# RWKV-7 tile of a hybrid decoder step: the first products taken over two heads in turn, and the squares released by their own masks

### What is the reference?

```
def step(s, inp):
    r_t, w_t, k_t, v_t, kk_t, a_t = inp
    sa = jnp.einsum('nhvk,nhk->nhv', s, kk_t)
    s = (s * w_t[:, :, None, :] - sa[..., None] * (kk_t * a_t)[:, :, None, :]
         + v_t[..., None] * k_t[:, :, None, :])
    return s, jnp.einsum('nhvk,nhk->nhv', s, r_t)
```

### What does the change do?

Three edits, one on each engine.

PE: s1 now runs over the four groups b = 0..3 in the outer loop and over the heads in the innermost, so that consecutive products are of head 0 and head 1. It signals twice: after groups 0 and 1 of both heads (`s10`), and after groups 2 and 3 (`s11`). The second step is split: first the squares of both heads, each with a signal of its own (`sq0`, `sq1`), and behind them the products B'R and MT'V (`s20`, `s21`).

DVE: the masks A0, A1 and ET of both heads come first (`m10`, `m11`, each signalled by the drain that had stood ahead of G); MT, NT and G of both heads follow (`n10`, `n11`).

ACT: the copies A2 and A3 wait for `sq` instead of `s2`.

```diff
-    PER = ["turn"] + [f"{x}{h}" for x in ("s1", "s2", "s3", "s4", "s5", "s6", "s7", "s8")
+    PER = ["turn"] + [f"{x}{h}" for x in ("s1", "sq", "s2", "s3", "s4", "s5", "s6", "s7", "s8")
...
-    DVR = ["prod"] + [f"m1{h}" for h in range(2)] + [f"qx{h}" for h in range(2)]
+    DVR = ["prod"] + [f"{x}{h}" for x in ("m1", "n1", "qx") for h in range(2)]
...
         for h in range(2):
             m, b = mats[h], 4 * h
-            dve.wait_ge(r_pe, P_.at(f"s1{h}", i))
+            dve.wait_ge(r_pe, P_.at("s10", i))
             masked(m["A0"], b, "low16")
             masked(m["A1"], b + 1, "up16")
             masked(m["ET"], b + 1, "up32off")
+            dve.drain().then_inc(r_dve, 1)
+        for h in range(2):
+            m, b = mats[h], 4 * h
+            dve.wait_ge(r_pe, P_.at("s11", i))
             masked(m["MT"], b + 2, "up32")
             masked(m["NT"], b + 3, "up32incl")
-            dve.drain()
...
-        for s, pairs in (("s2", (("A2", 0), ("A3", 1))), ("s3", (("A0", 0), ("A1", 1))),
+        for s, pairs in (("sq", (("A2", 0), ("A3", 1))), ("s3", (("A0", 0), ("A1", 1))),
...
-        for h in range(2):
-            b = 4 * h
-            if h == 0:
-                pe.wait_ge(r_act, A_.at("tok", i))
-            four(b, lambda k: (head(stQ, h, k), head(stB, h, k)))
-            four(b + 1, lambda k: (head(stB, h, k), head(stQ, h, k)))
-            four(b + 2, lambda k: (head(stK, h, k), head(stQ, h, k)))
-            four(b + 3, lambda k: (head(stK, h, k), head(stR, h, k))).then_inc(r_pe, 1)
+        pe.wait_ge(r_act, A_.at("tok", i))
+        for b, lhs, rhs in ((0, stQ, stB), (1, stB, stQ), (2, stK, stQ), (3, stK, stR)):
+            for k in range(4):
+                for h in range(2):
+                    last = mm_(ps[:, 4 * h + b, k * P:k * P + P], head(lhs, h, k), head(rhs, h, k),
+                               start=True, stop=True)
+            if b % 2:
+                last.then_inc(r_pe, 1)
         for h in range(2):
             b = 4 * h
             pe.wait_ge(r_dve, D_.at(f"m1{h}", i))
-            A0, A1, MT = mat(h, "A0"), mat(h, "A1"), mat(h, "MT")
+            A0, A1 = mat(h, "A0"), mat(h, "A1")
             four(b, lambda k: (A1(k), A0(k)))
-            four(b + 1, lambda k: (A0(k), A1(k)))
+            four(b + 1, lambda k: (A0(k), A1(k))).then_inc(r_pe, 1)
+        for h in range(2):
+            b = 4 * h
+            pe.wait_ge(r_dve, D_.at(f"n1{h}", i))
+            MT = mat(h, "MT")
             four(b + 2, lambda k: (head(stB, h, k), head(stR, h, k)))
```

### Where does the old version spend its time?

One profiled execution on the slowest core, in us unless ns is written; L12 is line 12 of the kernel. 1 busy time (PEld: TensorE's weight loads), 2 busy tenths in 40 slices (PEclk: granted clock), 3 DMA queues, 4 the chain that ended last, 5 costly groups with the idle time before them and its releaser, 6 DMA issues.

```text
span 1965.7 us, 31838 instructions
## 1 busy us (share of the span) xinstructions
PE 1634.8 (83%) x12493; PEld 1458.5 (74%) x12493; DVE 764.2 (39%) x1378; ACT 436.1 (22%) x612; POOL 282.5 (14%) x148
## 2 busy tenths in 40 slices
PE   3894589597887876999894995886999999999994
PEld 1893344396876844999794994874999999999993
DVE  3446633534534533111005546413333423433343
ACT  2012222221111102433222112211213213222321
POOL 2002023000000001565552003330000000000000
PEclk8997788786876787999897996796999999999997
DMA  8345689302022031444333432130766676786772
GB/s 308 129 149 207 269 307 378 131 1 86 0 86 87 0 134 62 134 144 139 145 123 122 149 114 72 47 104 22 267 214 248 243 270 230 242 287 220 257 255 91
DMA packets 51834, 318.17 MB, mean 162 GB/s; under 512 B 6384, under 2 KB 6528, under 8 KB 19712
## 3 DMA queue, kind: packets, MB, share of 16 engines
q1 hardware_dynamic: 44640, 289.91, 41.2%
q0 software_dynamic: 7136, 27.47, 4.0%
HBM read 312.97 MB, written 4.39 MB: 161 GB/s over the span
## 4 chain that ended last, share of the span: by engine, by line
PE 61%; issue 17%; DVE 10%; POOL 4%; ACT 3%; DMA 2%; DVEq 2%; ACTq 0%; SPq 0%; POOLq 0%
PE ps L316 19%; PE ps L1964 16%; PE ps L1276 7%; PE ps L1938 4%; POOL wsplit L295 4%; PE ps L1947 2%; PE ps L336 2%; PE ps L384 1%; PE ps L609 1%; DVE hT L425 1%; PE ps L1266 1%; DVE arena L1716 1%; PE ps L1704 1%; DVE hT L405 1%; PE ps L800 1%
## 5 line engine op out<-in xcount | busy, mean ns | idle before, releaser
L316 PE MATMUL ps<-hx_hi,wsplit 128*128 128x320 f32 x1376 | 310.5, 313 | 62.8 <-DVE hx_lo L441 54.2
L1964 PE MATMUL ps<-arena,ring 128*128 128x128 f32 x2816 | 323.1, 276 | 6.2 <-ACTq L2030 4.9
L1964 PEld LDWEIGHTS ps<-arena,ring 128*128 128x128 f32 x2816 | 320.0, 193 | 10.9 <-ACT arena L2028 6.2
L316 PEld LDWEIGHTS ps<-hx_hi,wsplit 128*128 128x128 f32 x1376 | 234.5, 191 | 66.9 <-issue 64.9
L295 POOL TENSOR_TENSOR wsplit<-ring,wsplit 128x2048 fp32r<-128x2048 f32 (+1 forms) x42 | 209.2, 4985 | 260.6 <-ACT wsplit L305 260.6
L316 PE MATMUL ps<-hx_lo,wsplit 128*128 128x320 f32 x688 | 214.7, 312 | 0.0
L1276 PE MATMUL ps<-arena 128*128 128x128 f32 (+1 forms) x960 | 141.4, 323 | 9.6 <-ACT arena L1233 8.9
L1276 PEld LDWEIGHTS ps<-arena 128*128 128x128 f32 (+1 forms) x960 | 136.9, 233 | 14.9 <-ACT arena L1233 10.5
L2059 DVE TENSOR_TENSOR arena<-arena,ps 128x128 f32<-128x128 f32 x88 | 25.2, 287 | 292.3 <-ACT arena L2015 292.3
L316 PEld LDWEIGHTS ps<-hx_lo,wsplit 128*128 128x128 f32 x688 | 131.2, 191 | 0.0
L316 PE MATMUL ps<-wexp,he_hi 128*128 128x256 f32 x704 | 127.8, 284 | 0.0
(11 more groups left out here) (331 smaller groups left out, 2367.7 us busy)
## 6 DMA issues: line engine op xcount, KB each, us to landing
ring<-in_exp_gu SPq DMA_DIRECT2D x91, 1024.0 KB, 4.9
ring<-in_w_mod SPq DMA_DIRECT2D x48, 1024.0 KB, 8.2
ring<-in_exp_down SPq DMA_DIRECT2D x32, 1408.0 KB, 7.7
ring<-in_ffn_gu SPq DMA_DIRECT2D x22, 1024.0 KB, 4.9
arena<-in_cache_v POOLq DMA_DIRECT2D x64, 256.0 KB, 5.6
arena<-in_cache_k SPq DMA_DIRECT2D x64, 256.0 KB, 5.4
ring<-in_w_in_o SPq DMA_DIRECT2D x16, 1024.0 KB, 4.9
ring<-in_w_in_e SPq DMA_DIRECT2D x13, 1024.0 KB, 4.9
```

The lines of the kernel that those rows point to most:

```text
L316: mm = nc.tensor.matmul(out, u, v, start=first and p == 0, stop=last and p == 2)
L1964: mm = nc.tensor.matmul(ps[:, j % 2, gu * CAP:gu * CAP + CAP], w[:, gu * KT + q, :], xg[:, q, :], start=q == 0, stop=q == KT - 1)
```

### How fast was the old version?

| what | value |
|---|---|
| median of 3 runs | 1970.79 us |
| lowest and highest run | 1966.89 and 1971.72 us |
| profiled execution, first to last instruction (its only time in the profile) | 1965.7 us |
| PE busy | 1634.8 us, 83% of the span |
| DVE busy | 764.2 us, 39% |
| ACT busy | 436.1 us, 22% |
| line 1276 (s1 to s8 of the four tiles), PE | 960 matmul records, 141.4 us busy |
| mean granted TensorE clock | 0.877 of full speed |

### What was expected?

PE alone was taken as the bound, with s1 on half the rows at half clock. Four tiles' 89.6 us less 4 x 13.9 gives 34 us off the 1970.8 us median: 1937 us, range 1930 to 1950.

### Faster or slower?

Faster: a run takes 1.6% less time than it did.

| what | before | after |
|---|---|---|
| median of 4 runs | 1970.78 us | 1938.53 us |
| lowest and highest | 1966.89 and 1971.72 us | 1935.53 and 1940.20 us |
| profiled execution, span | 1965.7 us | 1935.8 us |
| profiled execution, own time | not shown | 1937.51 us |
| mean granted clock | 0.877 | 0.884 |

The ratio of the runs is 0.9837, with a 95% interval of 0.9823 to 0.9851: the kernel is 1.6% faster, 32.3 us by the medians. The forecast was 1937 us.

A forecast was written before the change was run, and what follows sets the result against it.

The forecast's parts named there:

- What bounds it: First tile: PE alone in the chain for 39.18 us; s1's loads take 13.04 us on half the rows at half clock.
- four rises: In the four tiles before, the clock rose 2.7, 3.4, 2.7 and 2.5 us after the 128-row squares began.
- A pair at the price of one: In s1, two products on different row halves cost one step: 6.5 us at low clock instead of 13.0.
- The scaled estimate of 1.3 steps a pair: Dearer pair in s1, scaled from four-row-group packing: gain 30 us, 1941 us; kept only for the range.
- Rows 5: Trace rows of 64-row products at lines 1015 and 1018, starting in turn, each line keeping a 0.54 us step.
- DVE's 7.7 us: DVE's ten masks and two G of both heads, regrouped but unchanged in work: from 3.9 to 11.6 us after s1 starts.
- the mark: First mask of QT of head 1, timed from each tile's first s1 record; forecast about 13.9 us.
- 12.1 forecast for this case: Clock high from the start of s1: mark at 12.1 us; if in all four tiles, gain 41 us, 1930 us.
- The sum over the tiles: Time to the mark over four tiles: 89.6 us before, less 4 x 13.9, a gain of 34 us.
- The clock: Two full row halves in s1 raise the clock after about 3 us, so s1 ends near 5.0 us.
- The rival by which it waits for the squares: Clock rises only with the squares after s1: mark at 15.9 us, gain 26 us, 1945 us; chance 0.27.
- the two on overlap: In s1, pairs run one after the other, 1971 us (0.05), or row-group changes empty the array, 1995 us (0.02).

The follow-up runs named there:

- run 3: Kernel before, but each s1 product contracts over all 128 rows, mixing both heads; only the tile was read: marks 18.88, 18.58, 18.71 and 17.53 us.
- run 4: Changed kernel, but s1 alternates the heads after every four products instead of after each; one run, 1937.27 us.
- Run 9: The changed kernel measured once more, unaltered, on another chip; 1938.47 us, ratio 0.9845 to the kernel before.
- run 5: Kernel before with s1 in pairs only, plus useless PE products filling the wait for head 0's masks; 1949.12 us, ratio 0.9909 to the kernel before.
- run 8: Changed kernel plus useless identity products where PE waits at the start of each tile; 1928.40 us, ratio 0.9799 to the kernel before.
- run 1: Kernel before with s1 in pairs and nothing else, so one release and unsplit masks; 1970.52 us, ratio 0.9998 to the kernel before.
- run 6: Changed kernel with split masks, but both releases come after all of s1; 1954.77 us, ratio 0.9930 to the kernel before.

### Why was the prediction right?

*What bounds it.* PE alone, at half the clock, for 13 us: right, and run 3 supports what was only read from four rises: with the same records over all rows the clock rises within s1 in all four tiles.

*A pair at the price of one.* Right. In the first 3 us of s1 at 0.50 the first half of it is nearly done; s1's loads end at 5.1 to 5.3 us in the three tiles (forecast "near 5.0") and the first mask starts at 3.5 to 3.7 us (3.9). The two records of a pair start 0.007 us apart at the low clock, and the next pair 0.213 us after the first. The scaled estimate of 1.3 steps a pair would have given 1.0 us more; it doesn't hold for two row groups here. Two numbers under this step were a little off. The step within a head is 0.213 us and not 0.204, which is an average over 64 records of which three pairs overlap at the change of head; and 31 x 0.204 is 6.32 us, where the text has 6.39. Both are worth under 0.3 us a tile. Rows 5 were also read as a row group that changes at each record; in the program all eight records of line 1015 stand ahead of those of line 1018, so their turns in the trace are the same early starts that run 4 counts.

*DVE's 7.7 us and the mark.* First mask to last G is 400.97 to 408.76, 7.8 us, and the mark 13.99, 13.90 and 14.08 us in the tiles where the clock rose at about 3 us (13.9). The fourth, at full clock from the start, had 12.48 (12.1 forecast for this case). PE and DVE do end close together, though it is PE that ends last (B'R of head 1 isn't held up by the second G). The sum over the tiles is 35.2 us instead of 34.

*The clock.* The forecast was that it rises with two full halves, about 3 us after s1 begins; it does at 3.0 to 3.4 us in three tiles. The rival by which it waits for the squares falls, and so do the two on overlap. That it was 3 us in all three was luck. Over all profiles with strict turns, the clock was low at the start of s1 in 17 tiles; it rose at 2.9 to 3.4 us in 7 of them and at 5.4 to 6.2 us in 10, each time before the first square. Run 9 shows what the later rise costs: the marks of 14.6 and 14.8 us are 0.7 to 0.9 later, since the first half of s1 is nearly done at 3 us either way.

*What took some back.* The prediction had nothing behind the mark to take the gain back. The clock did, 2.4 us in the first two tiles. With the marks' 35.2 us instead of 34 the two misses partly cancel: the stage lost 32.8 us and the medians 32.3, against 34 forecast.

*What the prediction didn't ask.* It followed the change as one chain and gave its parts no price of their own. Before running it I priced the pairing alone at 18 us; it gives none. What I had left out is what a faster s1 does to PE behind it: not the wait for the masks of 4 us, which I had, but the clock that goes with it. The prediction's rivals had no price for an idle gap beyond its length either. The forecast held because the change as a whole leaves no gap: the longest wait of PE between s1 and the mark is 0.24 us.

### What carries over to other kernels?

Products that use half of the array's rows ran two at a time here, with consecutive ones on different halves and in different banks (two halves in one bank were not tried). Strict turns matter: after four products of one head, only three records overlap. Look for such products where a stage's records are of 64 rows and the clock is low. When PE gets faster in one place, ask for the wait that follows and count it twice: its own length and the clock that it may lose; splitting the next engine's work, so that its first results are early, may be what the speed-up needs to pay at all, as here, where neither part gained anything alone. Where PE must wait, useless products in a free bank can be cheaper than idleness; in runs 5 and 8 they were sized to end about when the wait did, and longer ones were not tried. And compare marks only between tiles in which the clock took the same course.

### What did the runs show of the hardware that was not expected?

After a wait of 4 us (run 1, four tiles) and one of 2.0 us (run 6, three tiles of four) the granted clock went from 1.00 to 0.50. It doesn't always: the first tile of run 6 kept it through the same 2.0 us, and in the fourth tile after the change it rose 0.4 us into the wait of 2.2 us that PE has ahead of s1 and stayed up. In run 1 it was low for some 13 us in three tiles, nearly all of them busy, and for 3 us in the fourth.

PE was busy without a gap for 13 us in s1 at 0.50, and the same number of records over all rows raised the clock after 3.3 to 6.2 us (run 3), so in these traces the rows used count as well. The Trainium skill, page "TensorE: Matmul & The Clock Gate", Part 1: The HAM clock gate, ties the clock to how busy PE is. By the profile's busy time alone the two s1 don't differ, so this case's trace goes beyond that rule.

Adding 36 records to a tile made the kernel 0.9% faster than the one without them (run 5). The 36 to 40 at the start of each tile took 11 to 13 us out of the stage (281.5 us against 292.9 and, in run 9, 294.7), and by the ratios 7 to 9 us out of the whole (run 8: 0.9799, after the change 0.9837 and 0.9845).
